# AB layer: the convolution's gate projection moves into the attention stage, and heads are paired across the key groups

## What was changed

The four pieces of `b_g` leave the projection stage. Six of their 32 products are made before attention's first scores, the others one to a step, into a bank of their own, so scores have three banks instead of four; VectorE multiplies the result into the convolution branch. Heads are dealt so that one tile holds a head of each key group: q and the attention gate are projected as two 64-column products into the two halves of a bank, the keys need no doubling, and two heads' outputs go into the halves of one bank and are gated at once. Panels of weights, their order and the rows of the output projection are dealt to match; attention's results lie in tiles of the modulation rows and no longer in `hT`.

```diff
         for i in range(7):
             ab_in.append(len(stream.panels))
-            add_cols(ktp(w["w_in_ab_2"][0]), i * PANEL, PANEL if i < 6 else HALF)
+            if i == 1:
+                add_pieces(w_ab, [(0, 512, 256), (256, 768, 128), (384, 1024, 128)])
+            elif i == 2:
+                add_pieces(w_ab, [(0, 896, 128), (128, 1152, 128), (256, 1280, 256)])
+            elif i == 3:
+                add_pieces(w_ab, [(0, 1536, 256), (256, 2304, 256)])
+            elif i == 4:
+                add_cols(w_ab, 2560)
+            elif i == 5:
+                add_cols(w_ab, 3072, HALF)
+            else:
+                add_cols(w_ab, 1792 if i else 0)
             if i < 6:
                 ada2[1].append(len(stream.panels))
                 add_cols(pkt(w["w_ada_2"][1]), i * PANEL)
...
-                pieces += [(n, j) for n in ("ga", "xb", "bg", "cg", "gb") for j in range(AT)]
+                pieces += [(n, j) for n in ("ga", "xb", "cg", "gb") for j in range(AT)]
...
-                            stream.issue(sp, AB_OUT + RING)
+                            stream.issue(sp, AB_OUT + 2)
...
-                            def double_keys():
-                                pe.wait_ge(loaded, 32)
-                                pe.wait_ge(moved_a, count(at_piece("k", 0)))
-                                for g in range(KV_HEADS):
-                                    pe.matmul(ps[:, ROPE_BANK + g], bigc("kdup").rearrange("p (g m) -> p g m", g=KV_HEADS)[:, g], kraw[:, 0],
-                                              start=True, stop=True).then_inc(doubled, 1)
...
-                                if name == "v":
+                                if name in ("q", "ga"):
+                                    base, step = (j * A_DIM, AT * A_DIM) if name == "q" else (c0 - j % 2 * (P - A_DIM), P)
+                                    for kt in range(KT):
+                                        for g in range(KV_HEADS):
+                                            at = base + g * step
+                                            ins = pe.matmul(bank[g * A_DIM:(g + 1) * A_DIM], slot[:, kt, at:at + A_DIM], hT[:, kt],
+                                                            start=(kt == 0), stop=(kt == KT - 1))
+                                elif name == "v":
...
                             stream.free(pe, ab_in[last_panel])
+                            total(pe, 4)
                             total(pe, 5)
...
-                                dve.tensor_tensor(conv(j), conv(j), bg[:, j], ALU.mult).then_inc(gated, 1)
...
-                    SCORES = (0, 1, 6, 7)
+                    SCORES = (0, 1, 6)
...
-                    work = [(t, h) for t in range(2 * TT) for h in range(A_HEADS)]
+                    OUT_BANKS, BG_BANK = (4, 7), 5
+                    out_of = lambda u: ps[:, OUT_BANKS[u % 2], 0:P]
+                    BG_FIRST, BG_PERIOD = 6, KT + 2
+                    bg_step = lambda i: divmod(i - 1 + BG_FIRST, BG_PERIOD)
+                    work = [(t, j, g) for t in range(2 * TT) for j in range(AT) for g in range(KV_HEADS)]
...
+                            def project_bg(j, kts):
+                                if j == 0 and 0 in kts:
+                                    pe.wait_ge(*stream.arrive(ab_in[6]))
+                                if j and 0 in kts:
+                                    pe.wait_ge(bg_gated, j)
+                                for kt in kts:
+                                    ins = pe.matmul(ps[:, BG_BANK], stream.slot(ab_in[6])[:, kt, j * P:(j + 1) * P], hT[:, kt],
+                                                    start=(kt == 0), stop=(kt == KT - 1))
+                                if KT - 1 in kts:
+                                    ins.then_inc(bg_proj, 1)
+                                    if j == AT - 1:
+                                        stream.free(pe, ab_in[6])
...
                                 for m in range(n):
-                                    ins = pe.matmul(ps[:, 4 + i % 2, 0:P], va[:, m, h // 4].rearrange("p c d -> p (c d)"), pT[:, i % BUF, m * P:(m + 1) * P],
-                                                    start=(m == 0), stop=(m == n - 1))
+                                    for g in range(KV_HEADS):
+                                        ins = pe.matmul(out_of(u)[halves[g]], va[:, m, g], pT[:, (2 * u + g) % BUF, m * P:(m + 1) * P],
+                                                        start=(m == 0), stop=(m == n - 1))
                                 ins.then_inc(outed, 1)
 
+                            project_bg(0, range(BG_FIRST))
                             for i in range(N + LAG + 1):
                                 if i < N:
                                     scores(i)
+                                j, kt = bg_step(i)
+                                if i and j < AT and kt < KT:
+                                    project_bg(j, [kt])
                                 if LAG <= i < N + LAG:
                                     turn(i - LAG)
-                                if i >= LAG + 1:
-                                    outputs(i - LAG - 1)
+                                if i >= LAG + 2 and (i - LAG) % 2 == 0:
+                                    outputs((i - LAG - 2) // 2)
...
+                            def gate_bg(j):
+                                dve.wait_ge(bg_proj, j + 1)
+                                dve.tensor_tensor(catB[:, j], ps[:, BG_BANK], catB[:, j], ALU.mult).then_inc(bg_gated, 1)
```

More of the change, by code:

```diff
@@ L98, in shape_constants @@
     win = np.where(np.abs(q - k) <= WINDOW, 0.0, MASKED)
-    put("kdup", np.stack([i[:, None] == g * A_DIM + i[None, :] % A_DIM for g in range(KV_HEADS)], 1))
     put("win", np.concatenate([np.zeros((L, L)), win], 1).reshape(TT, P, 2 * L).transpose(1, 0, 2))
@@ L236, in build, with add_pieces @@
         ab_in = []
+        w_ab, w_ab_out = ktp(w["w_in_ab_2"][0]), w["w_out_ab_2"][0]
+        def add_pieces(src, pieces):
+            add(lambda slot: [(src[:, :, c:c + n], slot[:, :, at:at + n]) for at, c, n in pieces])
         for i in range(7):
             ab_in.append(len(stream.panels))
-            add_cols(ktp(w["w_in_ab_2"][0]), i * PANEL, PANEL if i < 6 else HALF)
+            if i == 1:
[10 more added lines that the diff above has]
+                add_cols(w_ab, 1792 if i else 0)
             if i < 6:
@@ L243, in build @@
         AB_OUT = len(stream.panels)
+        half_rows = lambda g: w_ab_out[g * D // 4:(g + 1) * D // 4].rearrange("(kt p) n -> p kt n", p=P // 2)
         for i in range(2):
-            add_cols(ktp(w["w_out_ab_2"][0]), i * PANEL)
+            cols = slice(i * PANEL, (i + 1) * PANEL)
+            add(lambda slot, cols=cols: [(half_rows(g)[:, :, cols], slot[g * P // 2:(g + 1) * P // 2, 0:KT // 2]) for g in range(KV_HEADS)]
+                + [(ktp(w_ab_out[D // 2:])[:, :, cols], slot[:, KT // 2:])])
         C_IN = len(stream.panels)
@@ L2155, in build @@
                 qa = sb(ab, "qa", [P, AT, 2 * L])
[L2156 removed]
+                ka = sb(ab, "ka", [P, 2 * L])
                 kraw = sb(ab, "kraw", [P, 1, 2 * L])
[L2158 removed]
+                va = sb(ab, "va", [P, 2 * TT, KV_HEADS, A_DIM])
                 sga = sb(ab, "sga", [P, AT, 2 * L])
                 sgb = sb(ab, "sgb", [P, AT, 2 * L])
[L2161 removed]
+                weights = sb(ab, "weights", [P, AT, 2 * L])
                 up = sb(ab, "up", [P, AT, 2, L + 2])
@@ L2176, in build @@
                     rot_sin = conv_of[:, 0].rearrange("p (b t) -> p b t", b=2)
-                    items = [qa[:, j, L:] for j in range(AT)] + [ka[:, g, L:] for g in range(KV_HEADS)]
+                    items = [qa[:, j, L:] for j in range(AT)] + [ka[:, L:]]
                     ROPE_BANK = 4
-                    DOUBLE_AT, ROTATE_AT = 8, (9, 10, 13)
+                    ROTATE_AT = (9, 10, 13)
+                    turned_by = lambda r: range(2 * r, min(2 * r + 2, len(items)))
                     ssem = stage_sems(scope, "ab_")
-                    rotated, sin_done, cos_done, rope_done, conv_step, gated, doubled, k_moved = (
-                        ssem(n) for n in ("rotated", "sin_done", "cos_done", "rope_done", "conv_step", "gated", "doubled", "k_moved"))
+                    rotated, sin_done, cos_done, rope_done, conv_step, gated = (
+                        ssem(n) for n in ("rotated", "sin_done", "cos_done", "rope_done", "conv_step", "gated"))
                     loaded, turned, taps_done, zeroed, proj, moved_a, moved_v = (
@@ L2205, in _ @@
                             pool.memset(up[:, :, :, :], 0.0).then_inc(zeroed, 1)
-                            pool.wait_ge(proj, len(pieces))
+                            pool.wait_ge(col_steps, 8)
                             for j in range(2):
@@ L2209, in _, with rotate @@
                                 pool.wait_ge(gated, j + 1)
-                                pool.tensor_tensor(catT[:, AT + j], conv(j), sgb[:, j], ALU.mult)
```

(78 more changed lines are left out.)

31 lines of the change are left out of this document (14 added, 17 removed).

## The computation

```python
widths = (A_WIDTH, A_KV_WIDTH, A_KV_WIDTH, A_WIDTH, B_WIDTH, B_WIDTH, B_WIDTH, B_WIDTH)  # 512,128,128,512,512,512,512,512
q, k, v, g_a, xb, b_g, c_g, g_b = split_cols(modulate_2(x, shift, scale) @ w_in, widths)
o_a = window_attention(...)            # 8 query heads of 64, 2 key/value heads, sink; latent rows see 512 keys
o_ac = context_attention(...)          # context rows see 256 keys
o_b = b_g * short_conv(c_g * xb, conv_w)
y = jnp.concatenate([o_a * jax.nn.silu(g_a), o_b * jax.nn.silu(g_b)], axis=-1) @ w_out
x_new = layer_norm_2(DEEPNORM_ALPHA * x + gate * y, ln_g, ln_b)
```

## Where the time went without the edit

| | us |
|---|---|
| median of 3 runs (lowest to highest) | 1827.94 (1827.65 to 1832.27) |
| the profiled execution's own time | 1825.75 |
| its span | 1824.1 |
| TensorE busy in the span | 1541.4 (84%) |
| VectorE busy | 820.7 (45%) |
| ScalarE busy | 373.4 (20%) |
| last projection product to first scores | 1305.65 to 1311.47 |
| last head output to first product of the output projection | 1380.93 to 1382.01 |

### Its profile

How to read it: one execution, slowest core, us unless ns; L and a number is a source line. 1 busy time by engine, 2 the same in 40 slices (tenths; PEclk the granted TensorE clock), 3 DMA queues, 4 the chain that set the end, 5 groups by cost and what they waited for, 6 DMA issues and landing times. The chain is left out here.

```text
span 1824.1 us, 19295 instructions
## 1 busy us (share of the span) xinstructions
PE 1541.4 (84%) x7431; PEld 922.9 (51%) x7431; DVE 820.7 (45%) x1532; ACT 373.4 (20%) x705; POOL 193.5 (11%) x282
## 2 busy tenths in 40 slices
PE   4999963589999799476789868999889899999977
PEld 2877763578444444252334224544465447656563
DVE  2344648345354467541211123264674415566553
ACT  3121154111011100110000011100251124542230
POOL 0000016400000000002000000000251000203330
PEclk9799987667999899777989988999999999999998
DMA  9221002200777676469999982524300212121120
GB/s 352 85 92 47 1 1 47 53 22 10 272 243 263 225 272 219 177 251 417 415 389 368 391 348 104 183 92 161 138 1 23 92 46 93 47 92 47 48 70 23
DMA packets 127033, 283.72 MB, mean 156 GB/s; under 512 B 28600, under 2 KB 30936, under 8 KB 121691
## 3 DMA queue, kind: packets, MB, share of 16 engines
q1 hardware_dynamic: 123344, 266.78, 40.2%
q0 software_dynamic: 3600, 15.73, 2.1%
HBM read 312.90 MB, written 4.19 MB: 174 GB/s over the span
## 5 line engine op out<-in xcount | busy, mean ns | idle before, releaser
L2256 PE MATMUL ps<-hT,ring 128*128 128x512 f32 x400 | 176.0, 599 | 0.3 <-issue 0.3
L1312 PE MATMUL ps<-ring,hTx 128*128 128x512 f32 x320 | 139.2, 593 | 1.9 <-PEq L178 1.8
L2256 PEld LDWEIGHTS ps<-hT,ring 128*128 128x128 f32 x400 | 76.6, 192 | 95.4 <-issue 95.2
L2599 PE MATMUL ps<-hT,ring 128*128 128x512 f32 x256 | 111.8, 593 | 3.1 <-PEq L2506 2.7
L299 DVE SCALAR_TENSOR_TENSOR ada_acc<-ring,cact,ada_acc 128x512 f32<-128x512 f32 x154 | 104.1, 746 | 0.5
L1312 PEld LDWEIGHTS ps<-ring,hTx 128*128 128x128 f32 x320 | 60.4, 190 | 77.1 <-issue 77.1
L603 PE MATMUL ps<-hTx,ring 128*128 128x256 f32 x384 | 93.3, 400 | 5.3 <-PEq L178 5.3
L2099 PE MATMUL ps<-ring,hT 128*128 128x512 f32 x192 | 86.7, 611 | 2.7 <-ACT hT L2944 1.4
L603 PEld LDWEIGHTS ps<-hTx,ring 128*128 128x128 f32 x384 | 76.3, 201 | 20.3 <-issue 8.0
L2599 PEld LDWEIGHTS ps<-hT,ring 128*128 128x128 f32 x256 | 47.9, 190 | 61.0 <-issue 61.0
L1845 PE MATMUL ps<-ring,hTx 128*32 128x512 f32 x384 | 52.0, 690 | 24.9 <-DMA ring<-in_expert_w 24.9
(11 more groups left out here) (522 smaller groups left out, 2562.9 us busy)
## 6 DMA issues: line engine op xcount, KB each, us to landing
ring<-in_expert_w SPq DMA_DIRECT2D x24, 2048.0 KB, 15.1
far<-in_expert_w SPq DMA_DIRECT2D x24, 2048.0 KB, 18.4
ring<-in_w_in SPq DMA_DIRECT2D x16, 2048.0 KB, 13.7
ring<-in_ada_w SPq DMA_DIRECT2D x12, 2048.0 KB, 9.8
ring<-in_w_ada SPq DMA_DIRECT2D x12, 2048.0 KB, 8.8
ring<-in_w_in_c SPq DMA_DIRECT2D x10, 2048.0 KB, 7.9
ring<-in_expert_w POOLq DMA_DIRECT2D x32, 512.0 KB
far<-in_expert_w POOLq DMA_DIRECT2D x32, 512.0 KB
```

The source lines that it names most:

```text
L1312: ins = pe.matmul(ps[:, 2 + i % BANKS], hTx[:, kt, t * P:(t + 1) * P], stream.slot(n)[:, kt], start=(kt == 0), stop=(kt == KT - 1))
L2256: ins = pe.matmul(bank, slot[:, kt, c0:c0 + P], hT[:, kt], start=(kt == 0), stop=(kt == KT - 1))
L2599: ins = pe.matmul(bank, slot[:, kt, j % 4 * P:(j % 4 + 1) * P], hT[:, kt], **edge)
```

## Forecast, written ahead of the run

TensorE was taken to set the pace where the change acts. The terms, -30 + 2 + 2 + 8 + 3 = -15 us, rounded a little further down for undercounted idle time, gave 1812 us, range 1799 to 1823.

## Measured

The kernel needs nearly the same time, 0.35% less.

| | before | after |
|---|---|---|
| median (lowest to highest), us | 1827.43 (1824.99 to 1865.51, 18 runs) | 1821.87 (1814.06 to 1826.92, 18 runs) |
| ratio to before, 95% interval | 1 | 0.9965 (0.9954 to 0.9975) |
| span of the profiled execution, us | 1824.1 | 1818.3 |

What follows compares the result with a forecast made beforehand.

Steps and rivals of the forecast that it cites:

- The saving in the projection stage: Projection stage: 28 us of gate products leave, about 2 us of key-doubling products go for good; paired 64-column products cost 2 us.
- The tail of the stage: End of the projection stage: late load of the last modulation panel and VectorE's passes end it some 3 us after its products.
- the forecast mechanism: End of projection: last panel's slot freed 14 us before the end; load takes 8.8 us, VectorE's eight passes another 5.5.
- The six products ahead of the scores: Start of attention: six of the 32 gate products go into a stretch where TensorE was nearly idle, adding 1 to 2 us.
- Attention: Attention stage: grows by about 8 us with the other 26 gate products dealt in and the head outputs paired.
- the sum: Attention: 26 products cost 23 us, against 5 us of idle time filled and about 10 us saved on head outputs.
- Everything behind the AB layer: From the output projection to the kernel's end: no term in the forecast, so no change.
- the way to the other side: Projection: 64-column tiles don't overlap, 64 extra queries and gate products cost 56 us, kernel near 1865 us; chance of slower 0.08.

## Review

### Why the prediction was right in direction and wrong in size

The forecast was 1812 us, 15 us less; the kernel measured 1821.87 us, about 6 less. The main cause of the measured outcome: taking the gate projection's four pieces out of the projection stage saved 27.5 us there, and the largest part lost again is a wait of VectorE that the new order of the panels made, 10.7 us, which kept the stage open 11.4 us after its last product instead of 1.4. Further losses are 3.2 us ahead of the first scores, 4.2 in attention and 4.0 behind the layer. With only TensorE's sum of the fourth modulation panel moved two pieces forward, the kernel took 1809.84 us against 1829.0 for the kernel before on the same chip (ratio 0.9882, 0.9860 to 0.9904), and its trace from the projection to the first scores was 11.3 us shorter than that of the change.

Point by point:

- **The saving in the projection stage (forecast 30 us, 2 of them taken back by the pairs).** As forecast: 27.5 us net. Products of 64 columns ran in pairs at the price of one: the queries' 128 records took 30.17 us, where 64 records of full width had taken 29.96. The Trainium skill ("TensorE: Matmul & The Clock Gate", Part 3, measured speedup) gives a measured speedup of 2.38 for three column tiles of 32 columns; this trace agrees in kind, with two tiles of 64 at about twice the speed.
- **The tail of the stage (forecast 3 us, from a late load of the last panel). This is the step that failed.** The trace shows 10.1 us, and another reason. VectorE began its passes over the last panel at 1277.44 us with no wait: the panel lay ready. VectorE itself came late, after 10.7 us of idle time: its program has the update of the fourth modulation row ahead of the third piece of `c_g`, and TensorE makes the sum for that row only when it goes over to the next panel of projection weights, which in the new order of panels comes two pieces after the last piece of `c_g`. I had followed slots and loads, and not what stood behind what on VectorE. With that sum moved forward, the stage ended 3.3 us after its last piece and the wait for the load showed, 2.56 us: the forecast mechanism was there, under a larger one. The passes were mis-sized too: they took 7.9 us where 5.5 had been counted. With the sum moved forward they took 6.0 us and no longer ran beside GpSimd's gating. The Trainium skill ("PSUM — Partial Sum Buffer", Engine vs sequencer instructions) calls the queues of ScalarE, VectorE and GpSimd strictly first in, first out; the trace agrees, with two pieces of `c_g`, four transposed rows and a panel all held behind one unready sum.
- **The six products ahead of the scores (forecast 1 to 2 us).** 3.2 us. They took 7.24 us instead of the 5.2 that they take at full clock: TensorE had just stood idle for 8 us in the tail and 2 us behind it, and the granted clock was 0.50 of full, 1.2 GHz, in their first 3.6 us. With the six put into TensorE's wait at the end of the projection the first scores came 3.25 us after the end of the stage instead of 9.1, and the kernel took 1815.72 us (ratio 0.9920, 0.9902 to 0.9937).
- **Attention (forecast 8 us longer).** 4.2 us longer. For the whole change the sum has the right form and one term too small: output work fell by 15.0 us (29.0 to 14.0), not 10, although a single weight load only shrank from 191 to 136 ns. TensorE's idle time fell by 4.7 us (7.7 to 3.0), where 5 had been counted, and 23 - 15 - 5 gives 3. What the sum has wrong is that shorter output work takes time off by itself, as if TensorE had set the pace before. With the pairing alone, output work fell by the same 15 us and attention stayed at 69.65 us (before: 69.46), and the kernel took 1828.66 us (ratio 0.9997, 0.9980 to 1.0013). The pace was set by a loop through scores, softmax, ScalarE's copy and outputs, which closes once for two heads and holds the outputs of one head before (0.99 us) and of a pair afterwards (1.02 us): 5.22 and 5.35 us. Before the change TensorE was close behind that loop, busy 24.55 of 26.09 us over ten heads of the latent phase. The pairing made room, and the 23 us of dealt products filled that room, 4 us beyond it. What the products would cost without that room was not run.
- **Everything behind the AB layer (forecast no change).** 4.0 us longer in this trace: the output projection's first eight records took 5.37 us, the granted clock being 0.59 of full in their first 3 us, where they take 3.67 at full clock, and the next projection's first 128 took 57.15 us, where they had taken 55.54. What makes the clock fall there stays open. The kernel with the fourth sum moved shows the same loss; the one with the six products moved, the pairing alone and the one with a pair's outputs made one after the other show none. So these runs don't tie it to the change.

Against the forecast the tail came out 7 us longer, the part behind the layer 4 and the start of attention 1 us longer, and attention 4 us shorter. That TensorE would not overlap narrow products, the way to the other side that was named, did not happen.

### What to carry to other kernels

When pieces of work are taken out of a stage, or their order is changed, write down for every other engine what now stands ahead of what in its program, above all each wait for a sum or a load that used to be placed just in time: an engine that works its list in order passes one late item on to all that follow. A busy share of 90% doesn't say that an engine sets the pace; the pairing removed 15 us of the busiest engine's work and no time from attention. Look for the loop that closes across the engines, and for how much of the shortened work lies in it. Work that is taken off and work that is dealt in belong together: the first makes the gaps, the second is paid from them.

### What the runs showed of the hardware

Going over from paired 64-column products to a full-width one cost about 0.1 us. The latent scores, in the trace after, from start to next start: behind the paired outputs 0.96 us (1348.27 to 1349.23), elsewhere 0.86 us (1344.32 to 1345.18).

```profile
1344.32 1.02 PE L2427 MATMUL ps<-keys_of,qa 128*128 128x512 f32 x2
1345.18 1.02 PE L2410 MATMUL ps<-hT,ring 128*128 128x512 f32 x2
1346.04 0.60 PE L351 MATMUL ps<-consts,up 128*128 128x128 f32 x4
1347.25 1.09 PE L2445 MATMUL ps<-weights,va 128*64 128x128 f32 x16 [0.61 <-ACT weights L2536]
1348.27 1.13 PE L2427 MATMUL ps<-keys_of,qa 128*128 128x512 f32 x2
1349.23 1.02 PE L2410 MATMUL ps<-hT,ring 128*128 128x512 f32 x2
```

The Trainium skill ("TensorEngine Tiling (Array Packing)", Key Properties) says that a change of the tiling mode drains TensorE; the 0.1 us fits that, though no run here separates it from other causes. Over the 16 pairs it is an estimate of 1.6 us.

The granted clock differed between two kernels whose attention ended alike. Windows around the start of the output projection, TensorE's columns only; first after the change, then with the six products moved:

```profile
1369.00:1372.00 3.00, 1.33 (x19) 1.00 1.06 409
1372.00:1375.00 3.00, 2.75 (x4) 0.59 0.96 360
```

```profile
1369.50:1372.50 3.00, 1.28 (x18) 1.00 1.07 412
1372.50:1375.50 3.00, 2.80 (x7) 1.00 0.96 289
```

TensorE was busy 1.3 of 3 us in both, and the clock fell in one only. One trace of each doesn't say how often.
